# A new order of loads, transposes and selections in the front of a hybrid encoder step

## The edit

The slices of x come in a new order. All six later slices of chunk 0 are transposed early and kept (`xT`, three copied by ScalarE and three by VectorE); those of chunk 1 are transposed before their modulation is there and kept as well, in a new tile `xT1` (two copied by VectorE, four by ScalarE). `kept_high` and `kept_full` then make `h_hi` and `hx` from the kept slices. The first two slices of both chunks get `h_hi` from PSUM, with scale and shift (`first_high`), rather than from `hx`. Each adaptive load is three pieces (four, two and two slices) instead of two of four. The constants are issued behind x tiles 0 to 2, and x tiles 6 to 8 ahead of the third adaptive load. `select` turns the four 128x128 blocks by transposes, and `modulation` adds the four groups by a reduction; `sel` goes. The order of work on TensorE, ScalarE, VectorE and GpSimd follows, and the matmuls on zeros are `keep_busy(9)`, `keep_busy(1)` and `bridge(7)` where there were `keep_busy(8)` and `bridge(5)`.

```diff
-T_ORDER = [("p", c, k) for a in range(3) for c in range(2) for k in (2 * a, 2 * a + 1)]
-T_ORDER += [("p", 2, 0), ("p", 2, 1)] + [("p", c, k) for c in range(2) for k in (6, 7)]
-T_ORDER += [("s", 2, 0)] + [("p", 2, k) for k in range(2, 4)] + [("s", 2, 1)] + [("p", 2, k) for k in range(4, KT)]
-
-HI_ORDER = T_ORDER[:18] + [T_ORDER[m] for m in (18, 19, 20, 22, 21, 23, 24, 25)]
-LOW_ORDER = [x for x in T_ORDER if x[0] == "p"]
+LATER = [("p", c, k) for c in range(2) for k in range(2)] + [("e", 1, k) for k in range(2, KT)]
+LATER += [("p", 2, 0), ("p", 2, 1), ("s", 2, 0), ("p", 2, 2), ("p", 2, 3), ("s", 2, 1)] + [("p", 2, k) for k in range(4, KT)]
+
+HI_ORDER = [("p", c, k) for a in range(3) for c in range(2) for k in (2 * a, 2 * a + 1)]
+HI_ORDER += [("p", 2, 0), ("p", 2, 1), ("s", 2, 0)] + [("p", c, k) for c in range(2) for k in (6, 7)]
+HI_ORDER += [("p", 2, 2), ("p", 2, 3), ("s", 2, 1)] + [("p", 2, k) for k in range(4, KT)]
+LOW_ORDER = [x for x in HI_ORDER if x[0] == "p"]
 
 SPARE_UNIT = 2
 BANK_BEFORE = {5: 3, 6: 0}
 DVE_LOW = (1, 2)
 
-EARLY = (4, 5, 8, 9, 14, 15)
-LATER = [tau for tau in range(len(T_ORDER)) if tau not in EARLY]
+EARLY = [("p", 0, k) for k in range(2, KT)]
+DVE_COPIES = (4, 5)
+DVE_ORDER = [2, 3, 0, 1, *DVE_COPIES] + list(range(10, len(LATER)))
+
+
+def full_count(m):
+
+    return DVE_ORDER.index(m) + 1
+
+
+ADA_PIECES = (0, KT // 2, 3 * KT // 4, KT)
...
-    def transposed_bank(tau):
-        if tau == 2:
+    def transposed_bank(m):
+        if m == 2:
             return s_ps[:, 0, :]
-        return proj_ps[:, 2, :] if tau == 3 else t_ps[:, tau % 2, :]
+        return proj_ps[:, 2, :] if m == 3 else t_ps[:, m % 2, :]
...
     def copied(eng, e):
-        eng.wait_ge(xc_a if e < 3 else xc_v, e % 3 + 1)
+        eng.wait_ge(xc_v if e % 2 else xc_a, e // 2 + 1)
+
+    def copied_second(eng, k):
+        m = LATER.index(("e", 1, k))
+        if m in DVE_COPIES:
+            eng.wait_ge(hx_done, full_count(m))
+        else:
+            eng.wait_ge(xc1_a, m - DVE_COPIES[-1])
...
             def load_ada(a):
-                for h in range(2):
-                    k = slice(KT // 2 * h, KT // 2 * (h + 1))
+                for h in range(3):
+                    k = slice(ADA_PIECES[h], ADA_PIECES[h + 1])
...
             load_x(0)
-            sp.dma_start(consts[:], consts_d).then_inc(ld_c, 16)
             load_x(1)
             load_x(2)
+            sp.dma_start(consts[:], consts_d).then_inc(ld_c, 16)
             load_x(3)
             load_x(4)
             load_x(5)
...
             load_w(0)
             load_w(1)
             load_ada(1)
-            load_ada(2)
             load_x(6)
             load_x(7)
+            load_x(8)
+            load_ada(2)
             load_ada(3)
-            load_x(8)
             load_w(2)
             sp.dma_start(cosT[:], cos_d).then_inc(ld_cs, 16)
...
-                    if a < 4 and k % (KT // 2) == 0:
-                        pe.wait_ge(ld_ada[a][k // (KT // 2)], 16)
+                    if a < 4 and k in ADA_PIECES:
+                        pe.wait_ge(ld_ada[a][ADA_PIECES.index(k)], 16)
...
                 for m in range(4):
-                    mm = pe.matmul(o_ps[:, 9 * m:9 * m + 9], part[:, a % 2, P * m:P * (m + 1)], sel[:], start=True, stop=True)
+                    mm = pe.transpose(o_ps[:, P * m:P * (m + 1)], part[:, a % 2, P * m:P * (m + 1)], ident[:])
...
-                    if m >= 4:
-                        pe.wait_ge(hx_done, m - 1 if m >= 6 else m - 3)
+                    if 4 <= m < 6:
+                        pe.wait_ge(hx_done, full_count(m - 4))
+                    elif m >= 6 and m - 2 in DVE_COPIES or m >= 12:
+                        pe.wait_ge(hx_done, full_count(m - 2))
+                    elif m >= 8:
+                        pe.wait_ge(xc1_a, m - 2 - DVE_COPIES[-1])
...
                     pe.wait_ge(wlo_v, wo_low_count(k))
                     output(ms, k)
 
-            keep_busy(8)
+            keep_busy(9)
             x_transpose(0, 1)
             early_transpose(0, 1)
+            keep_busy(1)
+            early_transpose(2, 3)
             ada(0, range(0, 4))
-            early_transpose(2, 3)
+            early_transpose(4, 5)
             ada(0, range(4, KT))
-            early_transpose(4, 5)
+            x_transpose(2, 3)
             select(0)
-            x_transpose(2, 3)
-            bridge(5)
+            bridge(7)
             first_products(0, w_hi)
-            first_products(1, w_hi)
-            x_transpose(6, 7)
             first_products(2, w_hi)
-            first_products(3, w_hi)
+            x_transpose(4, 5)
             first_products(0, w_lo)
             first_products(2, w_lo)
-            ada(1, range(0, 4))
-            ada(1, range(4, KT))
+            first_products(1, w_hi)
+            first_products(3, w_hi)
+            x_transpose(6, 7)
+            ada(1, range(0, 6))
+            x_transpose(8, 9)
             first_products(1, w_lo)
             first_products(3, w_lo)
+            ada(1, range(6, KT))
+            low_pair(0, 0)
             select(1)
-            low_pair(0, 0)
             low_pair(1, 0)
-            ada(2)
             high_pair(0, 1)
-            x_transpose(10, 11)
-            select(2)
             high_pair(1, 1)
             low_pair(0, 1)
             low_pair(1, 1)
+            ada(2)
+            x_transpose(10, 11)
+            select(2)
+            x_transpose(12)
             high_pair(0, 2)
             ada(3)
             high_pair(1, 2)
-            x_transpose(12, 13)
             select(3)
-            x_transpose(16, 17)
             low_pair(0, 2)
             low_pair(1, 2)
-            x_transpose(18, 19)
+            x_transpose(13, 14)
             high_pair(0, 3)
             high_pair(1, 3)
-            x_transpose(20)
+            x_transpose(15)
             low_pair(0, 3)
-            x_transpose(21)
+            x_transpose(16)
             low_pair(1, 3)
-            high_products(4, range(KT), range(22, len(T_ORDER)))
+            high_products(4, range(KT), range(17, len(LATER)))
             low_products(4, range(KT))
             high_products(5, range(KT))
             low_products(5, range(KT))
...
-            def h_high(*which):
-                for m in which:
-                    kind, c, k = HI_ORDER[m]
-                    tau = T_ORDER.index(HI_ORDER[m])
+            def h_high(*xs_):
+                for x in xs_:
+                    kind, c, k = x
                     if kind == "s":
                         act.wait_ge(hs_done, k + 1)
                         act.activation(h_hi[:, 2, 4 * k:4 * k + 4, PW2:CW], hs[:, k], ACT.Copy).then_inc(hhi_done, 1)
                     else:
+                        act.wait_ge(hx_done, full_count(LATER.index(x)))
+                        i = LOW_ORDER.index(x)
                         pw = CW if c < 2 else PW2
-                        act.wait_ge(hx_done, LATER.index(tau) + 1)
-                        i = LOW_ORDER.index(HI_ORDER[m])
                         act.activation(h_hi[:, c, k, 0:pw], hx[:, i % HX, 0:pw], ACT.Copy).then_inc(hhi_done, 1)
+
+            def first_high(*ms):
+                for m in ms:
+                    _, c, k = LATER[m]
+                    act.wait_ge(mod_done, 1)
+                    act.wait_ge(xt_done, m + 1)
+                    act.activation(h_hi[:, c, k, :], transposed_bank(m)[:, 0:CW], ACT.Identity, bias=shT[:, k, 0:1],
+                                   scale=s1T[:, k, 0:1]).then_inc(hhi_done, 1)
 
             def early_copy(e):
                 act.wait_ge(xe_done, e + 1)
                 act.activation(xT[:, e, :], early_bank(e)[:, 0:CW], ACT.Copy).then_inc(xc_a, 1)
 
-            def early_high(*es):
-                for e in es:
-                    _, c, k = T_ORDER[EARLY[e]]
+            def second_copy(*ms):
+                for m in ms:
+                    act.wait_ge(xt_done, m + 1)
+                    act.activation(xT1[:, LATER[m][2] - 2, :], transposed_bank(m)[:, 0:CW], ACT.Copy).then_inc(xc1_a, 1)
+
+            def kept_high(c, *ks):
+                for k in ks:
                     act.wait_ge(mod_done, k // 2 + 1)
-                    copied(act, e)
-                    act.activation(h_hi[:, c, k, :], xT[:, e, :], ACT.Identity, bias=shT[:, k, 0:1], scale=s1T[:, k, 0:1]).then_inc(hhi_done, 1)
-
-            def early_full(*es):
-                for e in es:
-                    _, c, k = T_ORDER[EARLY[e]]
-                    i = LOW_ORDER.index(T_ORDER[EARLY[e]])
+                    if c == 0:
+                        copied(act, k - 2)
+                    else:
+                        copied_second(act, k)
+                    src = (xT, xT1)[c][:, k - 2, :]
+                    act.activation(h_hi[:, c, k, :], src, ACT.Identity, bias=shT[:, k, 0:1], scale=s1T[:, k, 0:1]).then_inc(hhi_done, 1)
+
+            def kept_full(*ks):
+                for k in ks:
+                    i = LOW_ORDER.index(("p", 1, k))
```

(198 more changed lines are left out.)

## The computation

```python
mod = jax.nn.silu(c) @ w_ada + b_ada              # c: 9 rows, w_ada: 1024 x 3072
shift, scale, gate = jnp.split(mod, 3, axis=-1)
h = layer_norm(x) * (1.0 + scale) + shift         # 1152 x 1024
proj = h @ w_in                                   # 1024 x 2304, split into q, k, v, gates, u
```

## Where the time went without the edit

| what | value |
| --- | --- |
| time, median of 3 runs (lowest to highest) | 432.78 us (432.03 to 433.84) |
| the profiled execution's own time | 432.73 us |
| its span | 430.9 us |
| TensorE matmuls busy | 416.3 us (97%) |
| VectorE busy | 267.9 us (62%) |
| ScalarE busy | 128.2 us (30%) |
| GpSimd busy | 128.5 us (30%) |
| granted TensorE clock, mean | 0.995 |
| chain that ended last: TensorE, DMA, ScalarE, VectorE | 91%, 3%, 2%, 2% |
| DMA in the first five fortieths of the span | 285, 427, 413, 412, 269 GB/s |

### Profiler output for the unedited kernel

One profiled execution on the slowest core, in us unless ns is written; L12 is line 12 of the kernel. 1 busy time (PEld: TensorE's weight loads), 2 busy tenths in 40 slices (PEclk: granted clock), 3 DMA queues, 4 the chain that ended last, 5 costly groups with the idle time before them and its releaser, 6 DMA issues.

```text
span 430.9 us, 6719 instructions
## 1 busy us (share of the span) xinstructions
PE 416.3 (97%) x2601; PEld 366.9 (85%) x2601; DVE 267.9 (62%) x531; ACT 128.2 (30%) x314; POOL 128.5 (30%) x103
## 2 busy tenths in 40 slices
PE   8699999999999999999999999999999999999993
PEld 3477889989999999899999998999988888888883
DVE  6646683111137766737766455685588988888875
ACT  2847632220210003434245163362472000000000
POOL 1368742201223220283241322521002333333300
PEclk9999999999999999999999999999999999999997
DMA  8999700608511301201200120102483122222231
GB/s 285 427 413 412 269 2 0 245 4 247 186 50 60 108 33 51 54 8 51 53 3 8 49 55 6 51 0 58 104 275 118 64 105 86 86 84 82 80 145 51
DMA packets 24071, 48.14 MB, mean 112 GB/s; under 512 B 11364, under 2 KB 14884, under 8 KB 22728
## 3 DMA queue, kind: packets, MB, share of 16 engines
q1 hardware_dynamic: 24040, 47.72, 32.2%
HBM read 41.71 MB, written 6.36 MB: 112 GB/s over the span
## 4 chain that ended last, share of the span: by engine, by line
PE 91%; DMA 3%; ACT 2%; DVE 2%; SPq 1%; issue 1%; POOL 1%; DVEq 0%; POOLq 0%; ACTq 0%
PE proj_ps L729 16%; PE proj_ps L730 15%; PE proj_ps L731 15%; PE proj_ps L859 8%; PE proj_ps L861 8%; PE proj_ps L860 8%; DMA wada<-w_ada 3%; PE s_ps L765 3%; PE s_ps L593 2%; PE proj_ps L719 2%; PE s_ps L788 2%; PE proj_ps L687 1%; PE proj_ps L674 1%; PE proj_ps L675 1%; PE o_ps L812 1%
## 5 line engine op out<-in xcount | busy, mean ns | idle before, releaser
L729 PE MATMUL proj_ps<-h_hi,w_hi 128*128 128x384 f32 x384 | 133.4, 347 | 0.0
L731 PE MATMUL proj_ps<-h_hi,w_lo 128*128 128x384 f32 x384 | 129.1, 336 | 0.0
L730 PE MATMUL proj_ps<-h_lo,w_hi 128*128 128x384 f32 x384 | 129.1, 336 | 0.0
L1474 POOL TENSOR_TENSOR w_lo<-w_raw,w_hi 128x1024 fp32r<-128x1024 f32 x16 | 41.1, 2571 | 137.1 <-ACT w_hi L1004 137.0
L729 PEld LDWEIGHTS proj_ps<-h_hi,w_hi 128*128 128x128 f32 x384 | 72.3, 188 | 2.9 <-issue 1.1
L730 PEld LDWEIGHTS proj_ps<-h_lo,w_hi 128*128 128x128 f32 x384 | 72.3, 188 | 0.8
L731 PEld LDWEIGHTS proj_ps<-h_hi,w_lo 128*128 128x128 f32 x384 | 72.2, 188 | 0.0
L859 PE MATMUL proj_ps<-wo_hi,m_hi 128*128 128x512 f32 (+1 forms) x152 | 59.0, 388 | 0.0
L861 PE MATMUL proj_ps<-wo_hi,m_lo 128*128 128x512 f32 (+1 forms) x152 | 58.4, 384 | 0.0
L860 PE MATMUL proj_ps<-wo_lo,m_hi 128*128 128x512 f32 (+1 forms) x152 | 58.4, 384 | 0.0
L1247 DVE SCALAR_TENSOR_TENSOR mixed<-th,proj_ps 128x384 f32<-128x384 f32 x24 | 13.3, 553 | 56.9 <-ACT th L1018 56.9
(11 more groups left out here) (189 smaller groups left out, 596.9 us busy)
## 6 DMA issues: line engine op xcount, KB each, us to landing
w_raw<-w_in SPq DMA_DIRECT2D x18, 512.0 KB, 5.3
wada<-w_ada SPq DMA_DIRECT2D x8, 1024.0 KB, 20.2
xs<-x_all SPq DMA_DIRECT2D x9, 512.0 KB, 8.8
xf<-x_all SPq DMA_DIRECT2D x9, 512.0 KB, 4.0
wada_late<-w_ada SPq DMA_DIRECT2D x2, 2048.0 KB, 8.9
y_out<-yr SPq DMA_DIRECT2D x8, 512.0 KB, 2.9
wo_raw<-w_out SPq DMA_DIRECT2D x4, 512.0 KB, 3.3
wo_rest<-w_out SPq DMA_DIRECT2D x4, 512.0 KB, 8.5
```

The source lines that it names most:

```text
L729: pe.matmul(bank[:, 0:CW], w_hi[:, w, k, :], hi, start=(k == 0), stop=False)
L730: pe.matmul(bank[:, 0:CW], w_hi[:, w, k, :], lo, start=False, stop=False)
L731: mm = pe.matmul(bank[:, 0:CW], w_lo[:, w, k, :], hi, start=False, stop=(k == KT - 1))
L1474: pool.tensor_tensor(w_lo[:, b % 2], w_raw[:, b % RAW], w_hi[:, b % 2].bitcast(F32), ALU.subtract).then_inc(wlo_done, 1)
```

## On the chip

New time over old: 1.006, so slower.

The changed kernel took 434.69 us (median of 7 runs, 434.01 to 436.76), the kernel before 432.55 us (7 runs, 432.03 to 433.84): a ratio of the means of 1.006, 95% interval 1.0035 to 1.0086. It is slower. The seven times lie in two groups: four of 434.01 to 434.69 us at a mean granted clock of 0.995 or 0.996, and three of 436.51 to 436.76 us at 0.992. The profile shown here is of the first group (432.8 us of span).

What follows compares the result with a forecast made beforehand. The prediction took TensorE to bound the kernel from about 20 us on. Its terms, 1.5 + 1.6 + 1.2 - 1.0 = 3.3 us of gain, led to 429.5 us, range 427.0 to 432.4.

Steps and rivals of the forecast that it cites:

- The first product about 1.5 us earlier: Front, behind the first adaptive load's arrival at 18.09 us: fewer slices waiting, shorter selection, VectorE step off the path; about 1.5 us.
- That lead carried on as a gain: From about 20 us TensorE bounds the kernel, so the 1.5 us saved in the front counts nearly whole.
- The later selections 0.55 us each: The three selections after the first, on TensorE: each 0.55 us shorter, 1.6 us together.
- The added reduction: Behind the selection, ahead of the first products: takes back perhaps 0.2 us, already inside the 1.5 us term.
- 1.2 us of idle time between 50 and 60 us won: TensorE idles 1.50 us there behind normalisation and rounding, which start earlier; 1.2 us of it counted as won.
- Given back: 1.0 us: Third adaptive step: load about 3.8 us later, little TensorE work around; eviction, selection, modulation, one rounding partly open, about 1.0 us.
- A wait costs what it lasts: Unstated assumption on TensorE's waits: the sum counted only their length, with no term for the clock.
- The strongest way to the other side (435 us): Third and fourth adaptive loads land late, their eviction, selection and modulation lie open; gain eaten, 435 us; no separate chance given.
- what the front gains or loses reaches the end whole: Whole kernel behind the front: a microsecond saved in the front should reach the end nearly whole.

## Review

### Why the prediction was wrong

The prediction was 429.5 us (427.0 to 432.4), a gain of 3.3 us; the changed kernel took 434.69 us, 2.1 us more than before. **Main cause:** the new order runs the third modulation step only when nothing is left for TensorE to do beside it. Before, the products of slices 2 and 3 stood between this step's matmuls and the use of its result; now they stand ahead of it. TensorE then waits 2.12 us behind the step's selection, and 1.28 us just ahead of the step for a rest that GpSimd makes late, 3.4 us together. With the matmuls, eviction, selection and first roundings of that step put where other work covers them, and all else of the change kept, both waits were gone and the kernel took 431.05 us, 1.3 us below the 432.32 of the kernel before in the same session.

- *The first product about 1.5 us earlier, by a shorter chain behind the first adaptive load, whose arrival hardly moves.* The size came out, 21.23 us instead of 22.77, but more than half of it by luck. The load's last piece landed at 17.23 us instead of 18.09, 0.86 us earlier (in six variants of the changed kernel at 16.16 to 17.32); why, no run shows. Behind the landing the chain got only 0.68 us shorter (4.00 instead of 4.68). About 0.5 us was expected from having two matmuls instead of four wait for the last piece; these two took 1.05 us, from 17.27 us on, and four had taken 1.06. Nor is the lead steady: in the traces of those six variants, whose work on TensorE is the same up to there, the first product stands at 21.21 to 21.97 us.
- *That lead carried on as a gain.* By 30 us it was spent. The changed kernel finishes the second adaptive step at 30.0 us, the one before at 27.95; but the one before had by then done four products (0.89 us) and four slices of transposes (1.3 us) less, so at equal work it would stand at about 30.1 us, an estimate. Two things used the lead up, and neither stood in the sum. The first products wait for their roundings, two pairs in 0.91 and 0.77 us where four products had taken 1.29. And the second step is split into six matmuls and two, 1.91 and 1.05 us instead of 1.92. With it joined to one piece, the next products came 0.56 us sooner after the transposes ahead of it; what that is worth in the time stays open (435.79 us in six executions, the clock low in five; 433.71 us in the sixth). The Trainium skill ("TensorEngine Tiling (Array Packing)", Tiling Modes) says that tiles of the array can run matmuls in parallel; the rows agree, since here two matmuls on 32 columns each took about as long as four (1.05 and 1.06 us).
- *The later selections 0.55 us each.* Nearly right: 0.44 us instead of 0.79 to 0.97, so 0.35 to 0.53 us each. The added reduction took 0.32 us on VectorE, where 0.2 was set.
- *1.2 us of idle time between 50 and 60 us won.* Right, a little small: TensorE idled 1.50 us there, and does not idle at all from 46 to 66 us in the changed kernel.
- *Given back: 1.0 us, behind a third adaptive load that lands late.* This is the step that failed, in its size and in its reason: the third step left TensorE waiting 3.4 us, not 1.0. The load did land later, at 34.83 us instead of 31.56 (3.3 us, where 3.8 was expected), but no wait of TensorE ended on it, because the new order takes the step only at 39.11 us. With the step's matmuls moved ahead of the low products they began at 36.00 us, 3.1 us earlier, and still did not wait for the load. With the load issued ahead of the x tiles, the two executions that kept their clock took 434.12 and 434.58 us, as without. What lies open is the chain of steps behind the matmuls: eviction, selection, reduction, modulation, two slices of hx, the bank that a third frees, and the first rounding. I saw that this step had little TensorE work around it and priced it at about 1 us; the time from the end of its matmuls (41.0 us) to the next product (44.94) was 3.9 us, with 1.7 us of TensorE's work in it. The 1.28 us for GpSimd's rest had no term in the sum at all; it went when the step's matmuls stood ahead of the low products.
- *A wait costs what it lasts.* Taken for granted, and not so. Behind the 2.12 us the clock falls in some executions. A trace that caught it, of the kernel with the earlier load, has products every 0.32 us instead of 0.17; the changed kernel's slower executions took 436.5 to 436.8 us rather than 434.0 to 434.7. With zeros multiplied in that wait all five executions took 434.23 to 434.89 us. So the clock explains the slower group, but not the loss: with the clock kept, the changed kernel is still 1.9 us slower than the one before (434.41, the mean of four, against 432.55).
- *The strongest way to the other side (435 us): the third and fourth loads land late and the chains of both steps lie open.* It came close in time, and half in reason: the chain of the third step did lie open, but not because of the loads, and the fourth step's did not.

The rest holds: what the front gains or loses reaches the end whole. In the changed kernel the first unit behind the front was 1.90 us late and the span 1.9 us longer; with the third step covered that unit came 1.73 us early (63.20 us instead of 64.93) and the span was 1.8 us shorter. Even then the gain is far from what was forecast: without the 1.0 us given back the terms of the sum come to 4.3 us. Of these the 1.4 us of lead lost by 30 us and 1.0 us of waits for roundings, which the sum did not have, leave about 1.9 us (an estimate), near the 1.7 us at the first unit and the 1.3 us in the medians. No run tried that sum as a whole.

### What to carry to other kernels

When a step is a chain over several engines (matmul, eviction, selection, modulation, rounding), measure the time from its last matmul to the first use of its result, and count how much work of the bounding engine the new order leaves beside it; here 3.9 us had 1.7 us of work, and the wait of 2.1 us that this left was most of what the step cost. Moving work early takes it away from the waits that it used to cover: here the products of slices 2 and 3, which had stood behind the third step. And when only some executions are slow, look at the granted clock by stretches before the median is explained.

### What the hardware showed that was not expected

- One wait of 2.12 us on TensorE, or of 1.44, was followed by a fall of its clock to the lower of its two levels (2.4 and 1.2 GHz) in part of the executions. Ahead of that wait lay an adaptive step, transposes and a selection. In one execution (with the third step's matmuls moved up) the granted clock was 0.57 from 42 to 46 us and 1.00 on both sides. The Trainium skill ("TensorE: Matmul & The Clock Gate", Part 1) says that the gate is set by how busy TensorE has been of late; the runs with work in the wait agree, with no fall in 13 executions.
- Whether the clock falls is not fixed by the program: the changed kernel kept it in four of seven executions. What decides it from one execution to the next stays open, and so does whether the kernel with the second step joined (five low of six) and the changed kernel (three low of seven) differ in that.
- Eight column-grouped matmuls in one piece took 1.92 us, and in pieces of six and two 1.91 and 1.05: a piece is paid by its fours. So the smaller last piece of the first load did not shorten the matmuls behind it: two took 1.05 us, four 1.06.
